# Hybrid encoder layer on one core: gate products of the merge computed beside S5 and kept in DRAM, PSUM emptied bank by bank, GLU and first branch beside attention

## The edit

What it does, in the order of the run:

- The two S5 windows of Z stay first. All other columns of w_in follow as 16 windows of 8 chunks, beside S5 and the latents: q, kv, memory queries, rest of q with the rotary key, then the **12 gate windows**. ACT drains each bank by bank, gates through the sigmoid into `gst` (two buffers), and SP stores each (655 KB) to `gate_keep` in DRAM.
- x is stored to `x_keep` in DRAM and its SBUF space reused; it comes back in the merge.
- An S5 step spans 10 chunks. On DVE `phases(0)` moves between the two u4 copies and `outputs(s)` ahead of `powers(s+2)`; part A of step s+1 waits for `outputs(s)`, part C for no later step.
- The latents' squares, sums and rounding lie beside gate chunks 89 to 116, token order ahead of them.
- **Bank by bank:** PE signals each bank of a window's last chunk (`bank_done`), ACT's `take` copies it and signals `bank_free`; the next window's first matmul into a bank waits for that bank alone. This holds for all windows from the gates to w_uv and GLU.
- GLU runs in two windows beside memory attention, the split of ys beside passes 1 and 2 on POOL and ACT, the branch of y_ssm (`bra`, 16 chunks) beside the last four heads; `take_part` multiplies it with the stored gate as `part[w]`.
- `mix2` is gone. The merge keeps 8 + 2 + 8 chunks a window (B, C, O), 72 in all, with B's and C's gates read back from DRAM, the sum of window w split beside the O chunks of w-1. Nothing but the FFNs is a loop any more.
- `swap` R0 and R1 use bank 6; DVE runs `rotate` between heads.

```diff
-        CH_MLA = CH_Z + 56 ... CH_FFN2 = CH_MERGE + 4 * 48
+        CH_MID = CH_Z + 16 ... CH_FFN2 = CH_MERGE + 4 * 10 + 4 * 8
...
+        order = [(("mid", w), 8, 3 if w == 3 else 4) for w in range(16)]
+        order += [(("uq", 0, 0), 4, 3), (("glu", 0), 4, 4), (("uq", 0, 1), 4, 3), (("uk", 0), 2, 4), (("glu", 1), 4, 4),
+                  (("uv", 0), 2, 4)]
+        for p in range(1, 4):
+            order += [(("uq", p, 0), 4, 3), (("uq", p, 1), 4, 3), (("uk", p), 2, 4), (("uv", p), 2, 4)]
+        order += [(("bra", w), 4, 4) for w in range(4)]
...
+        S5_A = [5 + 10 * s for s in range(S_STEPS)]
+        S5_B = [a + 3 for a in S5_A]
+        S5_C = [a + 8 for a in S5_A]
...
 # SP
+                        if n == 14:
+                            x_out()
+                    for g in range(12):
+                        if n == 8 * (4 + g) + 14:
+                            gate_out(g)
+                    if (key, j) == (("uk", 3), 0):
+                        parts_load()
+                    if item in (("B", 0, 6), ("B", 1, 0), ("O", 0, 0), ("O", 1, 0)):
+                        gate_load({("B", 0): 0, ("B", 1): 1, ("O", 0): 2, ("O", 1): 3}[kind, w])
+                    if item == ("B", 1, 2):
+                        x_load_back()
...
 # ACT, at chunk c0 + n + 3 of its own order
+                def take(key):
+                    for m in range(nb):
+                        if m < nb - 1:
+                            e.wait_ge(bank_done, done + m + 1)
+                        else:
+                            e.wait_ge(w_used, c0 + n)
...
+                        ins.then_inc(bank_free, 1)
...
 # PE
+                def banked(key, j, ahi, alo, cols=N, tokens=False):
...
+                            if first and q == 0:
+                                if prev:
+                                    e.wait_ge(bank_free, free - prev + min(m, prev - 1) + 1)
...
+                beside = {0: ["S0"], 2: ["S1", "T0"], 3: ["V0"], 5: ["S2", "T1"], 6: ["V1", "R0"], 7: ["S3", "T2"],
+                          8: ["V2"], 9: ["R1", "T3"], 10: ["V3"]}
...
 # DVE
-                phases(0)
                 for w in range(2):
+                    if w == 1:
+                        phases(0)
...
+                    outputs(s)
                     if s + 2 < S_STEPS:
                         powers(s + 2)
-                    outputs(s)
...
-                apply("mix2", x, rstd_mix, G_MIX, 8, out=hf2)
...
+                for p in range(1, 4):
+                    at = 4 * (p - 1)
+                    attention(MLA_ATT, AT_MLA + at, mla_p, mla_pT, lambda h: ymla[:, at + h, :],
+                              "b0 n0 b1 t0 o0 n1 b2 t1 o1 r0 n2 b3 t2 o2 r1 n3 t3 o3")
+                attention(MLA_ATT, AT_MLA + 12, mla_p, mla_pT, lambda h: ymla[:, 12 + h, :],
+                          "b0 n0 b1 t0 p0 o0 n1 b2 t1 n2 o1 p1 b3 t2 n3 o2 t3 p2 o3 p3")
```

More of the change, by code:

```diff
@@ L265, in build @@
[L265 to L273, removed]
+        assert L.at <= v0 + 71680
+        K = Region(h0)
+        qn = K.take("qn", [4, N])
+        qraw = K.take("qraw", [2, N])
+        qrope = K.take("qrope", [2, N])
@@ L382, in round_w @@
             slot = c % RAW
-            wait(e, raw_in[slot], 16 * (c // RAW + 1), i, 16 * per // RAW)
+            pairs = sum(1 for d in range(CH_MID + 24, CH_MID + 32) if d <= c and d % RAW == slot)
+            wait(e, raw_in[slot], 16 * (c // RAW + 1 + pairs), i, 16 * per // RAW)
             if c >= SPL:
@@ L445, in ffn_stream @@
                 visit(ce + j, kind, k, FFN_BLOCKS - 1, None, 0, "tail")
[L450 to L472, removed]
@@ L488, in build @@
[L488 to L504, removed]
@@ L505, in build @@
[L505 to L518, removed]
@@ new lines, in build, with shape, freed @@
+        BANKS_FREED = free_
+        assert c_ == CH_MERGE and win["uq", 0, 0][0] == CH_MLA and win["bra", 0][0] == CH_BRA
+        def shape(key, j):
+            if key[0] == "uq":
+                return UQ[j] + (QW,)
+            return 2 * j, 2, (3 * P if key == ("mid", 3) else WIN)
+        def freed(key, m):
+            c0, n, nb, done, free, prev = win[key]
+            return free + m + 1
+        merge = []
+        for w in range(5):
+            if w < 4:
+                merge += [("B", w, k) for k in range(8)] + [("C", w, k) for k in range(2)]
+            if w > 0:
+                merge += [("O", w - 1, k) for k in range(8)]
@@ new lines, in swap, with dense @@
+                def swap(un, p):
+                    e.wait_ge(bank_free, freed(("uq", p, un), 2))
+                    e.wait_ge(pT_ready, AT_MLA + 4 * (p - 1) + 2 + un if p else MEM_HEADS)
+                    if un:
+                        e.wait_ge(q_rotated, 2 * p + 1)
+                    e.matmul(banks[:, 6, 0:N], const[:, C_PERM:C_PERM + P], qraw[:, un], start=True,
+                             stop=True).then_inc(q_turned, 1)
+                def dense(key, j):
+                    kind = key[0]
+                    if kind == "uq":
+                        if key[1:] == (0, 0):
+                            e.wait_ge(hf_lo, AP["q"] + min(j, 2) + 1)
+                        banked(key, j, cqhi, cqlo)
+                    elif kind == "uk":
+                        if key[1] == 0 and j == 0:
@@ new lines, in take_part, with attention @@
+                def take_part(w):
+                    c0, n, nb, done, free, prev = win["bra", w]
+                    e.wait_ge(part_in, 64)
+                    for m in range(4):
+                        if m < 3:
+                            e.wait_ge(bank_done, done + m + 1)
+                        else:
+                            e.wait_ge(w_used, c0 + n)
+                        e.tensor_tensor(part[w][:, m], banks[:, m, 0:N], part[w][:, m], ALU.mult).then_inc(bank_free, 1)
+                def attention(att, A, p_sb, pT, out, steps):
+                    for step in steps.split():
+                        h = int(step[1])
+                        if step[0] == "b":
+                            biggest(att, A, h)
+                        elif step[0] == "n":
+                            normalise(att, A, h, p_sb)
+                        elif step[0] == "t":
+                            take_turned(att, A, h, pT)
+                        elif step[0] == "o":
+                            take_out(att, A, h, out(h))
+                        elif step[0] == "r":
+                            rotate(h, (A - AT_MLA) // 4 + 1)
+                        else:
+                            take_part(h)
```

1056 lines of the change are left out of this document (580 added, 476 removed).

## The program it belongs to

```python
x = x + 0.5 * swiglu(rmsnorm(x))                    # FFN1, 5632 wide
h = rmsnorm(x)
z = h @ w_in   # 1024 S5 input, 768 q latent, 512 kv latent, 64 rotary key, 512 memory queries, 3 x 2048 gates
y_ssm = gelu(s5(u)); y_ssm = y_ssm * sigmoid(y_ssm @ w_glu + b_glu)
y_mla = latent attention, 16 heads, block-causal    # w_uq, w_uk, w_uv
y_mem = attention of 4 heads into 256 memory tokens
merged = sig(g_ssm)*(y_ssm @ W_ssm) + sig(g_mla)*(y_mla @ W_mla) + sig(g_mem)*(y_mem @ W_mem)
x = x + merged @ w_out
x = x + 0.5 * swiglu(rmsnorm(x));  y = rmsnorm(x)   # FFN2
```

## Baseline

| | |
|---|---|
| runs | 3285.45, 3288.28, 3293.08 us; median 3288.28 |
| profiled execution | 3286.2 us, its span 3284.4 us |
| mean granted TensorE clock | 0.980 |
| TensorE busy | 95% of the span |
| HBM read and written | 436.81 MB, 4.47 MB |

### One profiled run, no edit

How to read it: one execution, slowest core, us unless ns; L and a number is a source line. 1 busy time by engine, 2 the same in 40 slices (tenths; PEclk the granted TensorE clock), 3 DMA queues, 4 the chain that set the end, 5 groups by cost and what they waited for, 6 DMA issues and landing times.

```text
span 3284.4 us, 51678 instructions
## 1 busy us (share of the span) xinstructions
PE 3128.5 (95%) x20640; PEld 3055.2 (93%) x20640; DVE 1135.7 (35%) x1825; ACT 1087.1 (33%) x1396; POOL 2087.8 (64%) x924
## 2 busy tenths in 40 slices
PE   8899999999999887899889999998999999999997
PEld 8899999999998886677689999998999999999997
DVE  7522222222247896644432121211322222222222
ACT  5233333333343444222323333332433333333332
POOL 7566666666678434333387666666766666666664
PEclk9999999999999998899999999999999999999998
DMA  6445445445445331222144444444454444454442
GB/s 215 122 147 149 151 147 150 150 147 149 151 135 183 103 94 43 68 74 82 50 135 148 154 143 152 144 151 131 138 151 147 149 151 147 149 151 147 150 150 96
DMA packets 237757, 442.90 MB, mean 135 GB/s; under 512 B 14224, under 2 KB 33232, under 8 KB 237648
## 3 DMA queue, kind: packets, MB, share of 16 engines
q1 hardware_dynamic: 237648, 441.34, 44.2%
HBM read 436.81 MB, written 4.47 MB: 134 GB/s over the span
## 4 chain that ended last, share of the span: by engine, by line
PE 76%; POOL 9%; DVE 9%; issue 5%; ACT 1%; DMA 0%; POOLq 0%; DVEq 0%; SPq 0%; ACTq 0%
PE banks L396 24%; PE banks L398 23%; PE banks L397 23%; POOL wlo L391 8%; PE banks L1239 2%; PE banks L1082 1%; PE banks L1266 1%; DVE memlo L1522 1%; POOL hlo L993 1%; DVE s5v L1426 1%; PE banks L1256 0%; PE banks L1210 0%; DVE u L1745 0%; PE banks L423 0%; PE banks L425 0%
## 5 line engine op out<-in xcount | busy, mean ns | idle before, releaser
L391 POOL TENSOR_TENSOR wlo<-raw,whi 128x1024 fp32r<-128x1024 f32 (+4 forms) x848 | 2006.7, 2370 | 1124.2 <-ACT whi L386 1123.2
L386 ACT ACTIVATE whi<-raw 128x1024 fp32r<-128x1024 f32 (+4 forms) x848 | 868.9, 1028 | 1742.4 <-PE banks L398 1629.8
L396 PE MATMUL banks<-hhi,whi 128*128 128x320 f32 x3952 | 1233.0, 312 | 45.1 <-POOL wlo L391 31.2
L397 PE MATMUL banks<-hlo,whi 128*128 128x320 f32 x3952 | 1225.8, 310 | 0.0
L398 PE MATMUL banks<-hhi,wlo 128*128 128x320 f32 x3952 | 1225.7, 310 | 0.0
L396 PEld LDWEIGHTS banks<-hhi,whi 128*128 128x128 f32 x3952 | 746.7, 189 | 50.4 <-issue 31.3
L397 PEld LDWEIGHTS banks<-hlo,whi 128*128 128x128 f32 x3952 | 746.6, 189 | 0.9
L398 PEld LDWEIGHTS banks<-hhi,wlo 128*128 128x128 f32 x3952 | 746.1, 189 | 0.0
L396 PE MATMUL banks<-phi,whi 128*128 128x320 f32 x1408 | 437.9, 311 | 23.9 <-DVE silu_g L1562 14.2
L397 PE MATMUL banks<-plo,whi 128*128 128x320 f32 x1408 | 437.1, 310 | 0.0
L398 PE MATMUL banks<-phi,wlo 128*128 128x320 f32 x1408 | 436.9, 310 | 0.0
(11 more groups left out here) (279 smaller groups left out, 3071.8 us busy)
## 6 DMA issues: line engine op xcount, KB each, us to landing
raw<-i_ffn_w_gate SPq DMA_DIRECT2D x176, 512.0 KB, 3.7
raw<-i_ffn_w_up SPq DMA_DIRECT2D x176, 512.0 KB, 3.6
raw<-i_ffn_w_down SPq DMA_DIRECT2D x176, 512.0 KB, 3.6
raw<-i_w_in SPq DMA_DIRECT2D x136, 512.0 KB, 3.7
raw<-i_w_post SPq DMA_DIRECT2D x80, 512.0 KB, 3.6
raw<-i_w_uq SPq DMA_DIRECT2D x16, 384.0 KB, 3.3
raw<-i_w_mem_k SPq DMA_DIRECT2D x8, 512.0 KB, 3.3
raw<-i_w_mem_v SPq DMA_DIRECT2D x8, 512.0 KB, 3.5
```

The source lines that it names most:

```text
L386: e.activation(whi[:, c % SPL, 0:size], raw[:, slot, 0:size], ACT.Copy).then_inc(w_hi, 1)
L391: e.tensor_tensor(wlo[:, c % SPL, 0:size], raw[:, c % RAW, 0:size], whi[:, c % SPL, 0:size].bitcast(F32), ALU.subtract).then_inc(w_lo, 1)
L396: e.matmul(out, hi_s, hi_m, start=start, stop=False)
L397: e.matmul(out, hi_s, lo_m, start=False, stop=False)
```

## A guess before measuring

TensorE (PE), busy 95%, bounds the kernel. From the profiled 3286.2 us the 150.2 PE loses in the middle is taken away and 53 put back: 3189.0, given as 3190, range about 3162 to 3238.

## On the chip

The kernel now needs 3.2% less time.

The changed kernel takes 3184.78 us in the median (3178.04 to 3186.05, 4 runs) against 3287.97 before: ratio 0.968, 95% interval [0.967, 0.970], 103 us less where 98 were forecast, and inside the range. Its profiled execution is 3178.04, the lowest of the four, 108 under that of before.

A forecast was written before the change was run, and what follows sets the result against it.

The forecast's parts named there:

- floor of the middle: From Z window 0 to FFN2's first matmul: PE's products at full-clock prices sum to 1147.7 of 1297.9 us.
- Merge, 253 to 259 us: Sign of being right: the 72 chunks of the merge take 253 to 259 us.
- 3 us for transfers: Merge: 12 transfers start within 7 chunks on SP's queue; 3 of the 2 + 3 us (0 to 23) for transfers.
- clock: Whole middle: few stretches with long PE waits and TensorE's lower clock are left; 3 us put back (0 to 12).
- S5's term: S5 beside the gates: from B to C DVE needs 17.4 to 19.3 us against 17.6; 1.1 a step, 9 (0 to 25).
- Handovers, 3 us: Between gate windows: next first bank free about 0.5 us early if ACT stands ready; 15 handovers, 3 us (0 to 12).
- the rival of a drain in ACT's order that gives nothing: Handovers, memory pass, passes: ACT's queue has other work ahead of drains, all at upper bounds; 3221 us, chance 0.10.
- Memory pass 5: Memory pass: ACT switches tables between exponentials and sigmoids before GLU drains; 5 us put back (2 to 12).
- GLU and first branch 3: GLU and first branch: heads lie between full chunks, p0 to p3 drain beside V; 3 us put back (1 to 8).
- Passes, 18 (12 to 24): Attention passes 1 to 3: PE waits 3.6 us at T3 for rotation and n3; 6 a pass, passes still about 65 us.
- The slower rival, transfers exposed: SP's queue: 32 transfers ahead of weight loads, 5.1 us each if unhidden, 163 against 97 won; 3352 us, chance 0.04.
- The port rival: DVE in chunks 5 to 96: S5 bound by the port shared with POOL, 47 us a step; 3221 to 3230, chance 0.15.

The follow-up runs named there:

- the first experiment: Changed kernel with R1 moved behind T3 on PE and r1 behind t3 on DVE in passes 1 to 3: 3162.04 us, 19.7 under the changed kernel's rerun.

## Afterwards

### Why the prediction came out as it did

- **The base held.** The floor of the middle and "take 150.2 away, put back what stays" gave 3189 for the profiled execution, which took 3178; 44.5 was to be put back, not 53. That these two lie so close is partly luck: the passes came 11.6 over their term, the gate stretch 13 under, and the other three places 7 under.
- **Merge, 253 to 259 us:** 253.5, 0.3 over its floor. Its gates and x come back from DRAM without a wait. The 3 us for transfers here was too much, as were the 2 beside S5; with doubled stores PE's few waits for wlo are as long as before.
- **Gate stretch.** The terms Z front, handovers, S5, latents, the first 2 of transfers, and clock, 24 together, came to 11, of which 6.4 are waits. Latents and token order cost nothing that a wait shows. *S5's term was the most mis-sized:* it charged the whole of five splits (12.1) to the chain from B to C, 17.4 to 19.3 us. A split costs DVE only if it falls into the chain while it lasts, and the chain ends sooner for it: 11.5 to 15.4 in seven steps and 18.2 in one, the only one in which PE waited (0.7). What that 1.1 a step left out is ACT: the `tz` copies made PE wait twice, 3.2 us. From one part A to the next it was 42 to 44 us, as said, but for one of 36, in which the 384-column window lies.
- **The order of outputs and powers** stands in the diff, and the prediction gave it no sentence and no price. It costs 61 us to undo it, since part A now waits for the outputs directly before it. The forecast was right there only because the change had it right, and that is luck: an order change on an engine whose operations can stretch several times over needs its own line in the sum.
- **Handovers, 3 us:** no wait of PE shows at those of the gate windows; with the bank signals undone on both engines they cost 35, so ACT did mostly stand ready, and the rival of a drain in ACT's order that gives nothing falls. (The cover named there, ACT idle for 64%, is a slip: ACT is busy for 33%, so it is 67%.)
- **Memory pass 5, GLU and first branch 3:** 1.8 and 1.8. PE waits once, 0.7, for a GLU drain that stands behind a table load.
- **Passes, 18 (12 to 24): 29.6, outside the bounds;** 73.1, 67.7 and 67.9 us where about 65 was the sign of being right. The mechanism, R1 directly before T3 and r1 before n3, was right and so was its wait (3.6 a pass, measured 11.2 to 11.5 in three). Two things failed. The clock was given 3 us in all places; it cost about 2 us behind each such wait, 6.4 in the passes by the first experiment. The argument that waits under 3 us keep the clock said nothing of the wait of 3.6 that the same text forecast, and the clock fell even behind waits of 1.6. And POOL's gating and splitting of ys and ym beside the passes stands in the change and got no term: it lengthened n2 to 6.45 us and made a wait of 4.6, and the passes were 4.6 shorter when one of four instructions was moved.
- **The slower rival, transfers exposed,** has no support: 12 more stores changed nothing. **The port rival** was tried from three sides: C earlier costs 45, a step of seven with it 30, a step of nine 8, most of that from ACT. The port is scarce, but these runs fit a price by what stands in front of a waiting consumer, and not one by a sum of busy time per step.

What stays open: why the clock falls behind a wait of 1.6 us in some executions and not in others; and how much of the gain S5's longer step gives by itself, since the gates can't be moved back into the merge without undoing the rest.

### What to carry to other kernels

When two engines share a port, rank their operations by who waits for them: the short operation that feeds TensorE goes ahead of the long independent batch, and other bulk work goes where no such operation is due. Price a TensorE stall with the slow stretch behind it: here series of stalls of mostly 4 to 8 us cost 0.6 to 0.7 as much again (6.4 on 11.2, 20 on 28.7, 24 on 35.9), and a single one of 1.6 us either nothing or as much again. Emptying PSUM bank by bank is worth up to 1.8 us at a handover that has dense work directly behind it, and between nothing and about 1 where attention or scan parts stand between. When a change adds a wait, look at what the waited-for engine has in front of the operation: the order that cost nothing before can cost most of the gain.

### What the runs showed that was not expected

- A wait for two semaphores on PE (`p_ready` and the rotation) was reported as "issue", 16.8 us of it with the wait at T2; with DVE's order changed, part of the same wait was put down to DVE. The neighbour engine's timeline named it in both cases.
- Halving T3's waits (11.2 to 5.3 us in three passes, other waits unchanged) saved 11.3 us in all, about what they had been; 9.5 of it stand in the three passes of the profiled executions.
- A packed step was not worse than a sparse one: steps of seven chunks with C at 6 beat steps of ten with C at 6, 3213 against 3228.
